# Even mixer: three f32r products for slots 5 to 9, split by ScalarE and POOL, and seven convolution taps behind the rotation

## The edit

A second set of splits, "el", covers slots 5 to 9. ScalarE makes the high copies in the two high buffers that slots 3 and 4 use, in turn, each as soon as the slot two before it has been multiplied; POOL makes the low parts in place. TensorE takes three f32r products for q and k (slots 5 to 7) and for the values (slots 8 and 9). On VectorE the second convolution pair runs 24 taps, then the rotation, then its last 7 taps. The mean's product and everything of the layer norm that follows it move one attention step later.

```diff
@@ -949,6 +949,9 @@
                     s.wait_ge(self.x + ".hi", i)
                     g.tensor_tensor(low, src, high.bitcast(F32), SUB).then_inc(*s.done(self.x + ".lo", i))
                     self.made += 1
+
+            def make_pool(self, g, s, n):
+                self.make_dve(g, s, n)
 
         def from_ring(name, n):
             i = slot(name, n)
@@ -2551,6 +2554,11 @@
         def even_splits():
             return InPlace("ev", ev.names, lambda i: (ev.low[:, (18360, 23904)[i]:(20408, 25952)[i]], []), None, from_ring)
 
+        ev.later_names = [("ev_in", i) for i in range(5, 10)]
+
+        def even_later_splits():
+            return InPlace("el", ev.later_names, lambda i: (ev.low[:, (18360, 23904)[i % 2]:(20408, 25952)[i % 2]], [("ev.in", 3 + i, 1)]), None, from_ring)
+
         ev.C_low, ev.oD_low = [ev.low[:, 25952 - at:25952 - at + 2048].rearrange("p (m t) -> p m t", m=4) for at in (4096, 2048)]
         ev.parts = {"C": (HT_low[:, 0:4, 256:512], ev.C_low[:, :, 256:512]), 1: (HT_low[:, 4:8, 256:512], ev.oD_low[:, :, 256:512]),
                     0: (ev.low[:, 14264:15288].rearrange("p (m t) -> p m t", m=4), ev.oD_low[:, :, 0:256])}
@@ -2584,14 +2592,25 @@
                     up3(g, w.pair(n - 3), (ev.hhi, ev.hlo), h * 128, b.ap[:, :]).then_inc(
                         *s.done("ev.in", n, h, frees=(slot("ev_in", n),) if h else ()))
 
+            later = even_later_splits()
+
+            def rows3_later(n):
+                for h in range(2):
+                    b = counts.take("ev.in", n, h)
+                    s.wait_emptied(b).wait_ge("el.lo", n - 5)
+                    up3(g, later.pair(n - 5), (ev.hhi, ev.hlo), h * 128, b.ap[:, :]).then_inc(
+                        *s.done("ev.in", n, h, frees=(slot("ev_in", n),) if h else ()))
+
             def tokens(n):
                 i = slot("ev_in", EV_V[n])
-                wait_slot(s, i)
+                s.wait_ge("el.lo", EV_V[n] - 5)
+                v = [x.rearrange("p (k c) -> p k c", k=8) for x in later.pair(EV_V[n] - 5)]
                 for x in range(4):
                     if x % 2 == 0:
                         b = counts.take("ev.v", n, x // 2)
                         s.wait_emptied(b)
-                    ins = proj_tm(g, i, 0, 256, b.ap[:, (x % 2) * 256:(x % 2) * 256 + 256], x * 128)
+                    ins = mm(g, b.ap[:, (x % 2) * 256:(x % 2) * 256 + 256],
+                             [q for k in range(8) for q in three([y[:, k, x * 128:x * 128 + 128] for y in (ev.hhi, ev.hlo)], [y[:, k, :] for y in v])])
                     if x % 2:
                         ins.then_inc(*s.done("ev.v", n, x // 2, frees=(i,) if x == 3 else ()))
 
@@ -2656,8 +2675,7 @@
             for n in (3, 4):
                 rows3(n)
             for n in range(5, 8):
-                begin(n)
-                rows(n, 0, 512)
+                rows3_later(n)
             bg.go()
             tokens(0)
             bg.go()
@@ -2676,11 +2694,11 @@
                     turned(t - 2)
                 if 3 <= t < 19:
                     values(t - 3)
-                if t == 1:
+                if t == 2:
                     b = counts.take("ev.mean")
                     s.wait_emptied(b).wait_ge("ev.tap", 3, 30)
                     mm(g, b.ap[:, :], [(ones, ev.C[:, m, :]) for m in range(4)]).then_inc(*s.done("ev.mean_ps"))
-                if t == 4:
+                if t == 5:
                     b = counts.take("ev.var")
                     s.wait_emptied(b).wait_ge("ev.sq")
                     mm(g, b.ap[:, :], [(ones, ev.sq[:, m * 512:m * 512 + 512]) for m in range(4)]).then_inc(*s.done("ev.var_ps"))
@@ -2758,12 +2776,15 @@
                         *s.done("ev.u", m, empties=("ev.in", EV_U[p], h)))
                     w.make_act(g, s, 2)
                 gate(p)
+            later = even_later_splits()
+            later.make_act(g, s, 1)
             for n in range(4):
                 for h in range(2):
                     i = EV_Q[0] + n
                     s.wait_ge("ev.in", i, h)
                     g.activation((ev.qT if n < 2 else ev.kT)[:, 2 * (n % 2) + h, :], counts.bank("ev.in", i, h)[:, :], ACT.Copy,
                                  scale=0.125 if n < 2 else 1.0).then_inc(*s.done("ev.qk", 2 * n + h, empties=("ev.in", i, h)))
+                later.make_act(g, s, n + 2)
             s.wait_ge("ev.lam0")
             g.activation(ev.lam[:, 0:2], ev.lam[:, 0:2], ACT.Exp).then_inc(*s.done("ev.lam1"))
             for n in range(2):
@@ -2778,10 +2799,10 @@
                     turned(t - 2)
                 if t >= 6 and t % 4 == 2:
                     values((t - 6) // 4)
-                if t == 2:
+                if t == 3:
                     s.wait_ge("ev.cent")
                     g.activation(ev.sq, ev.C.rearrange("p m t -> p (m t)"), ACT.Square).then_inc(*s.done("ev.sq"))
-                if t == 5:
+                if t == 6:
                     s.wait_ge("ev.var_ps")
                     for i in range(2):
                         c = slice(i * 256, i * 256 + 256)
@@ -2802,6 +2823,9 @@
             s.wait_ge("ev.og", 3)
             g.activation(ev.parts[1][0], ev.oD[:, :, 256:512], ACT.Copy).then_inc(*s.done("ev.high", 1))
 
+        def even_pool(g, s):
+            even_later_splits().make_pool(g, s, 5)
+
         def even_dve(g, s, bg):
             norm_dve(g, s, "even", HT, mod_weight("ada0", 0))
             g.memset(ev.Uv[:, :, :, 0:15].rearrange("p m s t -> p (m s) t"), 0.0).then_inc(*s.done("ev.pad", 0))
@@ -2839,7 +2863,7 @@
                 glu(2 * p)
                 glu(2 * p + 1)
                 s.own()
-                convolve(31)
+                convolve(24 if p else 31)
             bg.go(2)
             for i in rope_order:
                 a = (ev.qT if i < 4 else ev.kT)[:, i % 4, 0:256]
@@ -2848,6 +2872,7 @@
                 s.own().tensor_tensor(sw, counts.bank("ev.rope", i)[:, 0:256], cs("sin"), MUL).then_inc(*s.done("ev.rope", i, 0, empties=("ev.rope", i)))
                 s.own().tensor_tensor(a, a, cs("cos"), MUL).then_inc(*s.done("ev.rope", i, 1))
                 s.own().tensor_tensor(a, a, sw, ADD).then_inc(*s.done("ev.rope", i, 2))
+            convolve(7)
             s.wait_ge("ev.lam1")
             g.tensor_tensor(lam[:, 2:3], lam[:, 1:2], lam[:, 0:1], SUB).then_inc(*s.done("ev.lam", 0))
             s.own().tensor_scalar(lam[:, 3:4], lam[:, 2:3], -0.2, None, ADD).then_inc(*s.done("ev.lam", 1))
@@ -2870,19 +2895,19 @@
                     s.own().scalar_tensor_tensor(out=ev.sc[i % 3][0][:, 0:n], in0=ev.sc[i % 3][1][:, 0:n], scalar=ev.su[:, c + 1:c + 2],
                                                  in1=ev.sc[i % 3][0][:, 0:n], op0=MUL, op1=ADD).then_inc(*s.done("ev.p", i))
                 bg.go(4 <= t < 4 + ATTENTION_STEPS)
-                if t == 2:
+                if t == 3:
                     s.wait_ge("ev.mean_ps")
                     g.tensor_scalar(ev.R, counts.bank("ev.mean")[:, :], 1.0 / 512, None, MUL).then_inc(*s.done("ev.mean", empties=("ev.mean",)))
                     s.own().tensor_tensor(ev.C, ev.C, bc(ev.R.unsqueeze(1), (128, 4, 512)), SUB).then_inc(*s.done("ev.cent"))
-                if t in (7, 8):
-                    c = slice((t - 7) * 256, (t - 7) * 256 + 256)
-                    s.wait_ge("ev.root", t - 7)
-                    g.reciprocal(RN[:, c], RN[:, c]).then_inc(*s.done("ev.rstd", t - 7))
-                if t in (9, 10):
-                    m = slice(2 * (t - 9), 2 * (t - 9) + 2)
+                if t in (8, 9):
+                    c = slice((t - 8) * 256, (t - 8) * 256 + 256)
+                    s.wait_ge("ev.root", t - 8)
+                    g.reciprocal(RN[:, c], RN[:, c]).then_inc(*s.done("ev.rstd", t - 8))
+                if t in (10, 11):
+                    m = slice(2 * (t - 10), 2 * (t - 10) + 2)
                     s.wait_ge("ev.rstd", 1)
                     g.tensor_tensor(ev.C[:, m, :], ev.C[:, m, :], bc(RN[:, :].unsqueeze(1), (128, 2, 512)), MUL).then_inc(
-                        *(s.done("ev.ln") if t == 10 else s.done("ev.ln0")))
+                        *(s.done("ev.ln") if t == 11 else s.done("ev.ln0")))
             bg.go()
             v = even_out_splits()
 
@@ -4176,6 +4201,7 @@
             g.memset(hy.SC1, 0.0).then_inc(*s.done("sc.zero0"))
             g.memset(SC2[:, :, :], 0.0).then_inc(*s.done("sc.zero"))
             hybrid_pool(g, s)
+            even_pool(g, s)
             odd_pool(g, s)
 
         for engine_, who_ in ((tensor, "T"), (vector, "V"), (scalar, "A"), (pool, "G"), (sync, "S")):
```

## The computation

```python
def even_mixer(h_lat, h_ctx, rope, w_in, conv_w, conv_b, ln_g, ln_b, ..., lambda_init, ctx_out):
    p_lat = h_lat @ w_in                                   # 256 tokens x 1024 -> 2560 columns
    conv_lat = conformer_conv(p_lat[..., :EV_Q0], conv_w, conv_b, ln_g, ln_b)
    q_lat = apply_axial_rope(qk_heads(p_lat[..., EV_Q0:EV_K0]), rope)
    k_lat = apply_axial_rope(qk_heads(p_lat[..., EV_K0:EV_V0]), rope)
    v_lat = v_heads(p_lat[..., EV_V0:])
    ...                                                    # the same for the 256 context tokens, without rope
    o = lax.map(lambda qb: diff_attend(qb, k_all, v_all, lam), q_blocks)
    y_lat = jnp.concatenate([conv_lat, diff_merge(o, subln_g, lambda_init)], axis=-1) @ w_out

def conformer_conv(p_glu, conv_w, conv_b, ln_g, ln_b):
    a, gate = jnp.split(p_glu, 2, axis=-1)                 # 512 channels each
    u = depthwise_conv(a * jax.nn.sigmoid(gate), conv_w, conv_b)   # 31 taps
    return jax.nn.silu(layer_norm(u, ln_g, ln_b))

def diff_attend(q, k, v, lam):
    s = jnp.einsum('bhmqd,bhmkd->bhmqk', q, k).astype(F32) * (DIFF_DQK ** -0.5)
    p = jax.nn.softmax(s, axis=-1)
    p = p[:, :, 0] - lam * p[:, :, 1]
    return jnp.einsum('bhqk,bhkv->bhqv', p.astype(v.dtype), v)
```

## Where the time went without the edit

| | |
|---|---|
| time, median of 3 runs | 2696.63 us (2696.46 to 2699.44) |
| the profiled execution's own time | 2697.85 us |
| its span | 2696.0 us, granted clock 0.987 |
| TensorE matmul busy | 2612.8 us, 97% of the span |
| VectorE busy | 1265.9 us, 47% |
| ScalarE busy | 822.3 us, 30% |
| POOL busy | 53.7 us, 2% |
| stretch 1579 to 1621 us (slots 5 to 7) | TensorE 42.00, VectorE 41.96, ScalarE 4.34 us busy |
| stretch 1654 to 1718 us (attention) | TensorE 56.97, VectorE 44.63, ScalarE 39.14 us busy |

### One profiled run, no edit

The page is one execution under the profiler, slowest core; times in us unless marked ns, Lnnn a source line. Parts: engine busy times, 40 slices in busy tenths (PEclk is TensorE's granted clock), DMA queues, the critical chain, the costliest instruction groups (busy, mean ns, idle before and its releaser), DMA issues.

```text
span 2696.0 us, 50402 instructions
## 1 busy us (share of the span) xinstructions
PE 2612.8 (97%) x22466; PEld 1890.8 (70%) x22466; DVE 1265.9 (47%) x1987; ACT 822.3 (30%) x1231; POOL 53.7 (2%) x39
## 2 busy tenths in 40 slices
PE   8999999989999999999999999999999999989998
PEld 6889998968333333333333666799999987778998
DVE  3678777565101101101101497656555586554554
ACT  3534335453100000000000303544444453332443
POOL 0000000000000000000000000000000000141000
PEclk9999999999999999999999999999999999999999
DMA  9867767637899999999999423464555441003650
GB/s 377 323 248 299 281 250 281 261 114 297 344 386 420 421 420 421 420 420 420 421 421 420 185 94 119 178 237 179 197 185 176 153 161 44 1 19 123 253 188 32
DMA packets 95201, 686.92 MB, mean 255 GB/s; under 512 B 10624, under 2 KB 11776, under 8 KB 11904
## 3 DMA queue, kind: packets, MB, share of 16 engines
q1 hardware_dynamic: 94400, 681.35, 63.9%
q10 hardware_dynamic: 576, 2.26, 0.2%
HBM read 682.52 MB, written 1.05 MB: 254 GB/s over the span
## 4 chain that ended last, share of the span: by engine, by line
PE 83%; DMA 5%; DVE 5%; SPq 3%; ACT 3%; issue 1%; POOL 0%; DVEq 0%; ACTq 0%
PE ps L548 39%; PE ps L2286 14%; PE ps L968 13%; PE ps L2311 5%; DMA ring<-W 4%; PE ps L848 3%; SPq L4109 3%; PE ps L561 2%; PE ps L2314 2%; PE ps L1771 1%; DMA AR<-W 1%; PE ps L814 1%; PE ps L2294 1%; DVE FR L920 1%; ACT AR L1966 0%
## 5 line engine op out<-in xcount | busy, mean ns | idle before, releaser
L2286 PE MATMUL ps<-AR 128*32 128x512 f32 x2520 | 404.4, 593 | 11.2 <-DMA AR<-W 5.8
L548 PE MATMUL ps<-FR,FR 128*128 128x256 f32 x3120 | 388.8, 284 | 1.2 <-DVE FR L920 0.8
L548 PEld LDWEIGHTS ps<-FR,FR 128*128 128x128 f32 x3120 | 380.2, 192 | 3.3 <-issue 2.7
L920 DVE TENSOR_TENSOR FR<-ring,FR 128x2048 fp32r<-128x2048 f32 x129 | 294.1, 2291 | 143.0 <-ACT FR L904 142.9
L968 PE MATMUL ps<-FR,FR 128*128 128x256 f32 x2832 | 349.1, 283 | 0.0
L2286 PE MATMUL ps<-ring,AR 128*32 128x512 f32 x1960 | 344.5, 592 | 3.5 <-DMA ring<-W 2.1
L2406 DVE TENSOR_TENSOR AR<-AR,ps 128x256 f32<-128x256 f32 x70 | 29.6, 423 | 675.2 <-ACT AR L2369 359.4
L968 PEld LDWEIGHTS ps<-FR,FR 128*128 128x128 f32 x2832 | 343.8, 192 | 0.0
L904 ACT ACTIVATE FR<-ring 128x2048 fp32r<-128x2048 f32 x129 | 244.2, 1906 | 99.8 <-PE ps L968 81.2
L2286 PEld LDWEIGHTS ps<-AR 128*32 128x32 f32 x2520 | 110.5, 110 | 220.7 <-issue 218.5
L2369 ACT ACTIVATE AR<-ps 128x256 f32<-128x256 f32 x70 | 27.0, 386 | 654.1 <-PE ps L2286 654.1
(11 more groups left out here) (514 smaller groups left out, 3525.2 us busy)
## 6 DMA issues: line engine op xcount, KB each, us to landing
ring<-W SPq DMA_DIRECT2D x457, 1024.0 KB, 6.7
AR<-W SPq DMA_DIRECT2D x189, 1024.0 KB, 24.2
XT<-XIN ACTq DMA_DIRECT2D x2, 1024.0 KB, 8.6
cst<-CS SPq DMA_DIRECT2D x1, 1843.0 KB, 17.6
out<-XT SPq DMA_DIRECT2D x4, 256.0 KB, 2.2
sml<-SM SPq DMA_DIRECT2D x1, 970.5 KB, 13.7
cst<-CS ACTq DMA_DIRECT2D x1, 144.5 KB, 7.8
sml<-SM ACTq DMA_DIRECT2D x1, 16.0 KB, 5.2
```

Source lines behind the costliest of these rows:

```text
L548: ins = g.matmul(out, l, r, **kw)
L920: g.tensor_tensor(lo, src, hi.bitcast(F32), SUB).then_inc(*s.done(self.x + ".lo", i, frees=sl))
L2286: ins = g.matmul(bank.ap[group(i), :], mo.hg[e % 2][:, 4 * h + k, group(t)], w[n][:, k, :], start=j == 0 and k == 0, stop=j == 1 and k == ...
```

## Forecast, written ahead of the run

TensorE's product passes set the mixer's pace; their saving of about 13 us is cut to about 7 by VectorE, which then sets the attention's start, with 0 added in the attention: 2690 us, range 2685 to 2696.

## On the chip

Change in run time: +1.1%.

The kernel after takes 2730.48 us (2729.64 to 2731.82) beside 2698.03 us for the kernel before in the same comparison: ratio 1.0112, 95% interval 1.0091 to 1.0134. It is about 32 us slower where 7 us less were forecast.

A forecast was written before the change was run, and what follows sets the result against it.

The forecast's parts named there:

- POOL's pass on a slot, about 5 us, with ScalarE's copy inside the 11.3 us of the slot in front: In the mixer, POOL's pass and ScalarE's copy take some 7.5 us a slot, fitting inside the slot in front.
- The case against itself that the prediction took for the strongest: Mixer: POOL's passes and taps slow each other, passes over 12 us, taps a third longer; near 2704 us, slower 0.06.
- TensorE's saving before the scores, 13 us: Mixer slots 5 to 7 and two values slots in three f32r products: 3 x 2.5 + 2 x 2.7 us less.
- VectorE cuts it to 7 us at the first maximum: At the attention's start, VectorE's taps and lambda end near 1648 against 1654.76, leaving about 7 of TensorE's 13 us.
- 3.02 us behind at the rotation: At the mixer's rotation, VectorE was called only 3.02 us behind TensorE, then waiting 5.97 us for the first scores.
- The attention, 0 us give or take 2: In the attention, the mean's product and its wait only move by a step, counted as 0, give or take 2 us.
- POOL as a free engine: In the mixer, POOL makes each low part in about 5 us; the forecast counts no cost to VectorE.

## Looking back

### Why the prediction was wrong

The prediction said 2690 us, 2685 to 2696; the kernel takes 2730.48 us beside 2698.03 us before. The main cause is that POOL's passes were kept out by VectorE's convolution taps, and TensorE waited for them.

**The step that failed: POOL's pass on a slot, about 5 us, with ScalarE's copy inside the 11.3 us of the slot in front.** I took the pass from passes later in the kernel and carried it to a stretch in which VectorE runs one tap after another for 40 us. There a pass took 27.0 and 23.4 us. POOL's subtraction and VectorE's taps shut each other out: a pass issued 18 us into the taps ended 4.4 us behind the first break in VectorE's stream, while VectorE's next instruction stood; with VectorE idle a pass takes 4.6 us, so it had made no headway before. TensorE waited 33.5 us in two pieces and ran the slots behind the waits at a granted clock of 0.82 and 0.89, 3.9 us more. It was shown by taking the passes away: with the high copies in place of the low parts, the same number of products and nothing on POOL, the kernel took 2693.48 us, 37 us less. With a wait of VectorE of 0.12 us at every fourth tap the same passes took 4.6 to 5.2 us, TensorE waited for none of them, and the kernel took 2716.77 us.

The Trainium skill says it in SBUF — State Buffer, section Who interferes with whom: an instruction of VectorE with two SBUF inputs contends with a GpSimd instruction that reads SBUF, and the one that has the shared port pair keeps it for the whole instruction. A tap has two SBUF inputs and the pass reads two, and the traces agree on the whole-instruction hold: a tap that met a pass took 5.0 to 5.1 us instead of 0.75. The page also says that whoever issues first gets the pair. Here the measurement decides otherwise: a pass issued 22 us before the break was passed over by some 32 taps that were issued after it.

**This could be read before.** In the trace of the kernel before, the same line of VectorE, a TENSOR_SCALAR on 128x512 elements, took 0.42 us with POOL idle and 1.30 us when it began at 2343.58, beside a pass of POOL that ended at 2344.60 (durations in ns, least, median and most, then the start in us):

```profile
L3870 DVE TENSOR_SCALAR AR<-AR x1: 417/417/417, 2336.5 to 2336.5; 128x512 f32<-128x512 f32 x1
L3870 DVE TENSOR_SCALAR RN<-AR x1: 1302/1302/1302, 2343.6 to 2343.6; 128x512 f32<-128x512 f32 x1
```

I looked at POOL's durations and not at what VectorE did beside them.

**The case against itself that the prediction took for the strongest**, POOL's passes and VectorE's taps slowing each other until a pass takes over 12 us and TensorE waits, had the right engines, but 2704 us, and only 6 chances in 100 went to a slower kernel. It had the taps a third longer, and they were not longer at all beside the waiting passes (39.84 us before and after); with an exclusive hold the pass lasts as long as the stream, which has no bound near 12 us. The kernel ended 26 us beyond.

**TensorE's saving before the scores, 13 us:** right. With the high copies in place of the low parts and nothing on POOL, TensorE starts the scores at 1640.23 against 1653.60 before, and slot 3 at 1555.81 against 1556.25, so it gains 12.9 us in between. A values slot in three products took 11.56 us in the kernel after, estimated as 11.3 us, and 14.0 us before.

**VectorE cuts it to 7 us at the first maximum** (its first instruction of the attention), because its last 7 taps now stand between the rotation and the scores: right without the passes, where the first maximum came at 1646.93; 1648 was forecast and 1654.76 stood before, so it is 7.8 us earlier. The prediction calls VectorE 3.02 us behind at the rotation; those 3.02 us are VectorE's wait for TensorE, so it was ahead by them, and the working used them so.

**The attention, 0 us give or take 2:** too low. From the first maximum to the end the kernel before took 1041.2 us, the kernel after 1043.6 us and the one without passes 1044.1 us. All of that is lost early. Three instructions of VectorE behind the mixer serve as a mark, in the kernel before and in the kernel after:

```profile
1752.08 2.41 DVE L734 TENSOR_TENSOR HT<-HT 128x1024 f32<-128x1024 f32 x3 [0.48 <-ACT HT L756]
1786.54 2.41 DVE L734 TENSOR_TENSOR HT<-HT 128x1024 f32<-128x1024 f32 x3 [0.48 <-ACT HT L756]
```

They stand 97.3 us behind the first maximum before, 100.1 us in the kernel after and 100.4 us without passes, and the way from there to the end takes 943.9, 943.5 and 943.7 us. In the attention TensorE waits 8.0 us at its longest for the first combination on VectorE (1.9 us before), with the mean's product now queued behind that, and its granted clock is 0.91 in the 50 us behind the first maximum against 0.97 before. The kernel with the low parts on VectorE has the same order and the same wait (7.9 us) and loses 1.9 us by that mark; it took 1040.9 us to the end only because the rest was shorter, 941.7 us. What part of the loss the later step costs, and what part the wait and the clock, stays open.

**POOL as a free engine:** it was not. Even where the passes ran at once, with a wait of VectorE at every fourth tap, each cost VectorE 4.4 us: 60 taps with four passes and 15 waits went from 39.84 to 59.01 us, and TensorE waited 21.0 us for the rotation. VectorE makes a low part itself in 2.3 us. That version, with nothing on POOL, took 2699.47 us, the same as before (ratio 0.9994), so in every version measured the saving on TensorE is spent on the low parts; only without them does the change gain.

### What to carry to other kernels

Before work goes to POOL, look at what VectorE runs in the same stretch: if that is a stream of instructions with two SBUF inputs, as the taps are here, moving work to POOL can free nothing, and it can hold TensorE up for as long as the stream has no break. Take a pass's duration from a stretch with the same neighbour, and look in the trace for instructions of VectorE that are longer beside POOL than alone. If POOL must work there, pauses in VectorE's stream near the passes' issue bound the wait, and the price is the length of the pass on VectorE: here 4.4 us, where doing the work on VectorE costs 2.3 us.

### What the runs showed of the hardware

- A 128x2048 subtraction on POOL took 4.6 us with VectorE idle and 27.0 us beside taps that followed each other without a gap. The taps themselves were not slowed at all in that time (39.84 us for 60, as before): here the stream of VectorE won over a waiting pass.
- In these traces, whether a pass got in went with how long ago the stream last broke off. Issued 3.1, 3.4 and 3.7 us (five or six taps) behind a restart, it went in at the next tap with no pause in between; issued 6.1 us and more behind one, it had to wait for the next break in each of seven cases (passes of 7.0, 7.4, 7.6, 12.5, 23.4, 25.9 and 27.0 us). The limit between, and what makes it, were not isolated.
- Not every instruction of VectorE is touched: in the trace of the kernel before, four TENSOR_TENSOR with one input in PSUM took 0.68 to 0.69 us each beside a pass of POOL, no more than other instructions of that shape take. A TENSOR_SCALAR with its one input in SBUF was: two of them took 9.32 us beside the passes and 1.00 us without.
